# Splitting seven output tiles of a hybrid mixer on GpSimd instead of VectorE

## The diff under test

The low parts of tiles 0 to 6 are made by GpSimd, one after the other, behind its last weight split before the seam; VectorE keeps tile 7, and waits for the seven before it makes it. On TensorE `both(1)` goes from behind `keys_turn` to behind level 5, and each later tile moves up one place. The count of operations on every engine but these two is the same.

```diff
 def pool_program(pool):
         splits(BASE["hg"], BASE["ho"] + 2)
+        for k in range(KT - 1):
+            pool.wait_ge(sem("yh_hi"), k + 1)
+            pool.tensor_tensor(Bl[:, k, :], Yr[:, k, :], Bh[:, k, :].bitcast(F32), ALU.subtract).then_inc(sem("yh_lo"), 1)
         split_by_halves(BASE["ho"] + 2, 0)
...
 def dve_program(dve):
             if last:
-                y_low(0)
                 z_tile(h, 5)
...
             tt(hk[:, :], hk[:, :], hR[:, :], ALU.mult).then_inc(sem("kend_ready"), 1)
             if last:
-                y_low(1)
                 scores_in(h, 5)
-                y_low(2)
                 dve.drain()
...
         gates_in(BASE["hg"] + 5 * (HG_HEADS - 1))
-        y_low(3)
         states(HG_HEADS - 1)
-        for k in range(4, KT - 1):
-            y_low(k)
         row_sums(HG_HEADS - 1)
         row_scale(HG_HEADS - 1)
         mix_in(HG_HEADS - 1)
+        dve.wait_ge(sem("yh_lo"), KT - 1)
         y_low(7)
...
 def pe_program(pe):
         level(last, 4)
         both(0)
         level(last, 5)
+        both(1)
         level(last, 6)
         keys_turn(last)
-        both(1)
+        both(2)
         increments(last)
-        both(2)
+        both(3)
         output_rows(last)
-        both(3, 4)
+        both(4, 5)
         output_turn(last)
-        both(5, 6)
+        both(6)
         both(7)
```

## What the kernel has to compute

```python
def hybrid_mixer(h, ...):
    proj = h @ w_in
    xa, ga, q, f, v, g, m_a, m_b = jnp.split(proj, SPLIT_POINTS, axis=-1)
    y_a = rg_lru(conv(xa), ...) * gelu(ga)
    # 8 heads of 128 channels, decayed linear attention in chunks
    o = rms_norm_2(hgrn2_chunkwise(silu(q), kf, log_f, v), hg_norm)
    y_b = o * silu(g)
    y = sigmoid(m_a) * y_a + sigmoid(m_b) * y_b
    return y @ w_out          # unit "ho" below

x = x + hybrid_mixer(...)
```

## Where the time went without the edit

| what | before |
|---|---|
| time, median of 3 runs | 2828.54 us |
| time of the profiled execution | 2826.74 us |
| its span in the profile | 2824.8 us |
| granted TensorE clock, mean | 0.993 |
| PE busy | 2746.4 us, 97% |
| DVE busy | 1556.8 us, 55% |
| ACT busy | 955.5 us, 34% |
| POOL busy | 795.9 us, 28% |

### Its profile

How to read it: one execution, slowest core, us unless ns; L and a number is a source line. 1 busy time by engine, 2 the same in 40 slices (tenths; PEclk the granted TensorE clock), 3 DMA queues, 4 the chain that set the end, 5 groups by cost and what they waited for, 6 DMA issues and landing times.

```text
span 2824.8 us, 38975 instructions
## 1 busy us (share of the span) xinstructions
PE 2746.4 (97%) x16170; PEld 2258.3 (80%) x16170; DVE 1556.8 (55%) x1702; ACT 955.5 (34%) x1242; POOL 795.9 (28%) x466
## 2 busy tenths in 40 slices
PE   7999999999999999999999999999899999999997
PEld 4878777888788888788888888888777888888885
DVE  6478118986522324854445666666769534444436
ACT  4332117773311112455452222222334222222222
POOL 0111115203222223222222111111133744544552
PEclk9999999999999999999999999999999999999999
DMA  7211450022211112111111111111122111211112
GB/s 231 74 30 38 142 164 1 1 75 76 59 46 52 46 51 70 57 53 49 53 52 46 39 38 38 39 38 39 31 74 69 38 60 45 60 60 52 52 33 96
DMA packets 259561, 167.24 MB, mean 59 GB/s; under 512 B 5696, under 2 KB 252864, under 8 KB 259008
## 3 DMA queue, kind: packets, MB, share of 16 engines
q1 hardware_dynamic: 257952, 161.30, 19.0%
q10 hardware_dynamic: 1440, 3.51, 0.3%
HBM read 160.60 MB, written 4.19 MB: 58 GB/s over the span
## 4 chain that ended last, share of the span: by engine, by line
PE 60%; issue 26%; POOL 5%; DVE 5%; ACT 2%; DVEq 1%; DMA 0%; SPq 0%; ACTq 0%; POOLq 0%
PE PS L1880 10%; PE PS L1882 9%; PE PS L1881 9%; PE PS L2442 7%; PE PS L2444 7%; PE PS L2443 7%; POOL Wlo L528 5%; ACT exp L888 1%; DVE acol L1487 1%; PE PS L2057 1%; PE PS L2337 1%; PE PS L2344 1%; PE PS L1978 1%; PE PS L2194 1%; PE PS L2373 1%
## 5 line engine op out<-in xcount | busy, mean ns | idle before, releaser
L528 POOL TENSOR_TENSOR Wlo<-Wraw,Whi 128x1024 fp32r<-128x1024 f32 (+1 forms) x170 | 408.8, 2405 | 1421.4 <-ACT Whi L677 1421.4
L1880 PE MATMUL PS<-Bh,Whi 128*128 128x512 f32 x1664 | 660.1, 397 | 5.4 <-POOL Wlo L528 1.9
L1882 PE MATMUL PS<-Bh,Wlo 128*128 128x512 f32 x1664 | 649.2, 390 | 0.0
L1881 PE MATMUL PS<-Bl,Whi 128*128 128x512 f32 x1664 | 648.7, 390 | 0.0
L1880 PEld LDWEIGHTS PS<-Bh,Whi 128*128 128x128 f32 x1664 | 312.8, 188 | 76.2 <-DVE Bl L1252 5.2
L1882 PEld LDWEIGHTS PS<-Bh,Wlo 128*128 128x128 f32 x1664 | 312.6, 188 | 66.2
L1881 PEld LDWEIGHTS PS<-Bl,Whi 128*128 128x128 f32 x1664 | 313.0, 188 | 62.5 <-issue 0.7
L677 ACT ACTIVATE Whi<-Wraw 128x1024 fp32r<-128x1024 f32 (+1 forms) x170 | 176.3, 1037 | 329.0 <-PE PS L1882 326.6
L1880 PE MATMUL PS<-Hh,Whi 128*128 128x512 f32 x672 | 269.6, 401 | 5.0 <-issue 1.7
L1882 PE MATMUL PS<-Hh,Wlo 128*128 128x512 f32 x672 | 262.1, 390 | 0.0
L1881 PE MATMUL PS<-Hl,Whi 128*128 128x512 f32 x608 | 237.0, 390 | 0.0
(11 more groups left out here) (391 smaller groups left out, 4811.1 us busy)
## 6 DMA issues: line engine op xcount, KB each, us to landing
Wraw<-in_w_in SPq DMA_DIRECT2D x64, 512.0 KB, 4.0
adaV<-in_ada_w SPq DMA_DIRECT2D x16, 1024.0 KB, 5.2
Wraw<-in_odd_w_in SPq DMA_DIRECT2D x32, 512.0 KB, 4.0
Wraw<-in_w_up SPq DMA_DIRECT2D x32, 512.0 KB, 4.0
Wraw<-in_w_down SPq DMA_DIRECT2D x28, 512.0 KB, 4.3
Wraw<-in_even_w_in SPq DMA_DIRECT2D x24, 512.0 KB, 3.8
adaW<-in_ada_w SPq DMA_DIRECT2D x8, 1024.0 KB, 11.2
Wraw<-in_even_w_out SPq DMA_DIRECT2D x14, 512.0 KB, 3.8
```

The source lines that it names most:

```text
L528: pool.tensor_tensor(Wlo[:, slot, 0:tiles, :], Wraw[:, slot, 0:tiles, :], Whi[:, slot, 0:tiles, :].bitcast(F32), ALU.subtract).then_inc(lo ...
L1880: mm(out, Whi[:, u % 2, k, :], hi[:, k, c], start=(k == 0), stop=False)
L1881: mm(out, Whi[:, u % 2, k, :], lo[:, k, c], start=False, stop=False)
L1882: return mm(out, Wlo[:, u % 2, k, :], hi[:, k, c], start=False, stop=(k == KT - 1))
```

## Forecast, written ahead of the run

At the seam TensorE was taken as bound by VectorE's ladder, waiting 2.4 us for hk. With hk 13 us later, 2.7 us given back and about 2.3 returned, net plus 13, taken as 12: 2840.5 us, range 2832 to 2844.

## Measured

About level: a run takes 0.44% more time than it did.

| | before | after |
|---|---|---|
| time, median of 5 runs each | 2828.04 us (2826.61 to 2828.63) | 2840.84 us (2839.07 to 2841.55) |
| ratio to before | 1 | 1.0044, 95% interval 1.0033 to 1.0054 |
| span of the profiled execution | 2824.8 us | 2838.9 us |
| PE busy | 2746.4 us | 2751.0 us |
| DVE busy | 1556.8 us | 1562.0 us, with seven operations fewer |

The kernel became 12.8 us slower (2840.84 - 2828.04). VectorE lost seven operations of 1.22 us, 8.5 us of work, and yet is busy 5.2 us longer: its remaining operations became longer. That is the first thing to look for in the rows.

The account below looks back on a forecast made before the run.

Parts of the forecast that it names:

- Strict alternation: VectorE's ladder before hk at the seam: one GpSimd operation before nearly each ladder operation with two operands in SBUF.
- Up to seven interposed subtractions, 7 x 2.4 = 16.8, hk near 2050.5 instead of 2036.8, 13 us later: Rest of VectorE's ladder from about 2027.2: some 6.7 us of its own operations plus up to 16.8 us of GpSimd subtractions.
- Moving tile 1's products into the wait gives back 2.7 us, about 2.3 return as a wait before tile 7: TensorE at the seam: 2.7 us back behind the turn; one tile instead of two covers the last mix, costing 2.3.
- The subtractions don't collide with the ladder: Strongest way to the other side: hk about 2.4 us sooner, time near 2826 us; no chance of its own given.

## Review

### Why the prediction was right in its cause and off in two of its terms

**The main cause.** The change put seven GpSimd subtractions beside VectorE's ladder of the last head, the chain that TensorE waits for there. The two engines took turns, one subtraction before nearly each ladder operation: seven operations of VectorE became 2.0 to 2.2 us longer, and hk, the end of the ladder, came 11.4 us later, of the 13.8 us that the trace shows at the seam, from level 4 of that ladder to the first product of the next output unit. That this suffices was shown by adding the seven subtractions to the kernel before with nobody reading what they made: 12.3 us slower. That it is when they run, and not that GpSimd makes them, was shown by having GpSimd make four low parts behind hk: 2827.81 us against 2827.76, no change. That GpSimd's being busy and writing is not enough, and that its reading is what is left, was shown by fourteen fills of SBUF in the place of the subtractions: 2827.45 us, no change.

The Trainium skill, in "SBUF — State Buffer", section "SBUF: two separate sides", says that VectorE and GpSimd share a pair of SBUF ports under an exclusive lock, and that a VectorE operation with two SBUF inputs meets it only against a GpSimd operation that reads SBUF. By that rule subtractions hold the ladder and fills do not; the traces agree (2.7 us beside subtractions, 0.69 beside fills).

**"Strict alternation"**, read from two rows of the kernel before: right. The prediction saw one product that lasted 2.70 instead of 0.69 because of a GpSimd operation, and a pair of 4.11 us instead of 1.29, between whose halves another had got in, and concluded that a queue of GpSimd operations would be let in one by one. That is how the ladder ran. The operation that got in is the first of the two in this row of the kernel before; it begins at 2184.11, between the halves of a pair that begins at 2182.29:

```profile
2184.11 3.43 POOL L611 TENSOR_TENSOR Tl<-Tf,Th 128x512 fp32r<-128x512 f32 x2
```

**"Up to seven interposed subtractions, 7 x 2.4 = 16.8, hk near 2050.5 instead of 2036.8, 13 us later"**: the term was too large (and the two times lie 13.7 us apart, not 13). The seven held operations grew by 1.99 + 2.04 + 2.19 + 2.02 + 1.98 + 1.98 + 2.13 = 14.3 us, some 2.05 us for each subtraction and not 2.4. From the start of one held operation of 128x512 to the start of the next it was 2.65 to 2.96 us, less than the 2.4 and 0.69 that the two take alone, so they overlap in part; which part, the traces don't show. Another 0.65 us was lost to the weight split; the ladder gained 3.6 by losing one low part (1.55 with its wait) and by no longer being held at level 5 (2.0). Together hk came 11.4 us later, at 2048.2 on the clock of the kernel before, 2.3 us ahead of the prediction's 2050.5.

**"Moving tile 1's products into the wait gives back 2.7 us, about 2.3 return as a wait before tile 7"**: this step failed, as it put a change of TensorE's clock at nothing. Twelve products fewer lay behind TensorE's turn of the keys, as forecast (33 instead of 45 from the turn of the output to the next unit), and the wait of 2.4 us ahead of tile 7 came as forecast. But tile 2's products, which took tile 1's place right behind the turn of the keys, took 4.47 us at a mean granted clock of 0.56, where tile 1's twelve had taken 3.19 at 0.82. And tile 7's products, right behind TensorE's wait of 2.4 us, began at a granted clock of 0.5 and took some 4.6 us, where twelve at 1.00 take 2.7. These 1.3 and 1.9 us used up what was given back (with 0.4 us less of a wait for a weight split at its end), and the tail behind hk became 2.4 us longer instead of 0.4 shorter. With the old order put back in the changed kernel the time was 2839.21 us: the seam was 2.3 us shorter by the trace, though the times themselves do not separate the two orders.

So that the forecast of 2840.5 us came so close to 2840.84 was in part luck: a ladder taken 2.3 us too late and a tail taken 2.8 us too short nearly made up for each other, with the rest, 13.3 us to 12, taken off by rounding and judgement.

**"The subtractions don't collide with the ladder"**, the way to the other side, near 2826 us: it did not happen. With GpSimd busy beside the ladder, the ladder ran free only where GpSimd read nothing.

**Left open.** Why the products behind the turn of the keys stayed longer at 1.2 GHz in the new order. The length of TensorE's wait for hk ahead of that turn does not decide it: 8.9 us in the changed kernel, 11.0 with the old order put back, where the turn and the products behind it took 5.30 us, not 6.44. How much the new order costs in the whole is open too: each order has one trace, and of the 2.3 us at the seam about half came back later in that of the changed kernel.

### What to carry to other kernels

Before work is moved from VectorE to GpSimd, look at what VectorE does at that time: if it runs a chain of operations with two SBUF tiles, every GpSimd operation that reads SBUF can cost the chain nearly its whole length (here 2.0 to 2.2 us of 2.4), though VectorE's own work shrinks. A VectorE operation that is several times its usual length, and ends about one usual length after a GpSimd operation, is the sign: in the kernel before, one of 2.70 us ended 0.55 us after the weight split, where 0.69 is usual. Work for GpSimd belongs where VectorE has time to spare or reads one operand from PSUM.

### What the runs showed of the hardware that was not expected

A copy of 8 columns within SBUF, 0.17 us alone, was held for 2.30 us, until the last subtraction had ended: a tiny operation waits as long as a large one. (With fills it took 0.17 us, but there it fell for the most part into a gap between two of them, so whether a fill holds it stays open.) The masked copies, with their mask in SBUF and their data in PSUM, were not held at all: 1.50 us for two beside a weight split, 1.54 without one.
